# Keeping the residual with tokens on the partitions in a two-layer hybrid decoder trunk

### Which function is being tuned?

```python
mod = silu(c) @ w_ada + b_ada                     # 6 vectors of 1024: sh1, sc1, gt1, sh2, sc2, gt2
h = rms_norm(x, g_mix) * (1 + sc1) + sh1
q_a, k_a, v_a, q_b, k_b, v_b, gate_a, gate_b = split(h @ w_in)   # 512,128,128,512,512,512,1024,1024
q, k = rope(rms_norm(per head of 64))             # for both branches
y_a = swa(q_a, k_a, v_a, sinks) @ w_o_swa         # window of 128 keys, 8 query heads on 2 key heads
y_b = moba(q_b, k_b, v_b) @ w_o_moba              # own block of 256 keys and the top 3 of those before
x = x + gt1 * ((sigmoid(gate_a) * y_a + sigmoid(gate_b) * y_b) @ w_out)
h = rms_norm(x, g_mlp) * (1 + sc2) + sh2
x = x + gt2 * (relu(h @ w_up) ** 2 @ w_down)      # 4096 wide
```

### What does the change do?

x is kept **token-major**: a slot is 4 tiles of 128 tokens by 1024 features.
- **Ends.** x is loaded straight into its slots, and the float32 transposes of `load_x` and `store_out` are gone; each 128 by 512 piece of the output is written when the last `mlp_down` has updated it. Layer 0's x is not spilled: `c_out` reads the input again. The four rotation tables stay in memory for layer 0.
- **Norm.** ACT squares a row tile and sums it in the same instruction; a row is scaled to bfloat16 by ACT, POOL or DVE; 32 bfloat16 transposes for each block bring it feature-major, and ACT or DVE apply scale and shift as they take it out of PSUM.
- **Row products.** `c_out` and `mlp_down` take 128 tokens as the stationary operand and 512 weight columns as the moving one. The gate now varies along the free axis, so it is a row on all partitions (`gt1`, `gt2`); an update of x is two tensor-tensor instructions.
- **Gate rows.** `ada_gate` makes them for both layers: 4 loads of 1 MB, 8 matmuls of 256 columns for each, with the same column of silu(c) as all 128 stationary columns. 16 groups a layer are left for `ada_group` (8 of them for layer 0 beside the keys, from two buffers).
- **Queries.** All four blocks' queries are due ahead of attention; mixing of block s-1 is due beside attention of block s from s = 1 on.
- `mlp_up` squares straight into bfloat16.

```diff
+        sums = [sb(VB + 3808 + i * 32, (4,), F32) for i in range(3)]
+        xnb = [sb(T0 + 8192 + i * 2048, (1024,), BF16) for i in range(4)]
+        gt1 = sb(T0 + 30720, (1024,), F32)
+        gt2 = sb(T0 + 26624, (1024,), F32)
+        ytmp = [[sb(T0 + 16384, (512,), F32)], [sb(T0 + o, (512,), F32) for o in (16384, 30720, 32768)],
+                [sb(T0 + 8192 + i * 2048, (512,), F32) for i in range(4)]]
...
+        def ada_gate(l, c0, gt, bufs, half):
+            dma(gt, Raw(b_ada_d[l, c0:c0 + 1024].partition_broadcast(128)), 'sp')
+            for q in range(4):
+                wA = bufs[q % len(bufs)]
+                cols = slice(c0 + q * 256, c0 + (q + 1) * 256)
+                dma(wA, Raw(w_ada_d[l, :, cols].rearrange("(kc p) c -> p kc c", p=128)), 'pool')
+                pm = ps((256,), more=True, line='ada')
+                for k in range(8):
+                    sc = silc[:, k:k + 1]
+                    mm(pm, Raw(sc.ap.to_broadcast([128, 128]), sc.keys), wA[:, k], k == 0, k == 7)
+                g = gt[:, q * 256:(q + 1) * 256]
+                tt(g, pm, g, ALU.add)
+                if half:
+                    ts(g, g, 0.5, None, ALU.mult, engs=('dve', 'pool'), fast=2)
...
-        adab = [sb(T0 + 18176 + i * 4096, (8, 256), BF16) for i in range(3)]
+        adab = [sb(T0 + i * 4096, (8, 256), BF16) for i in range(2)]
...
         def load_x(t, after=()):
-            xi = xin[t % 8]
-            dma(xi, Raw(x_d[t * 128:(t + 1) * 128, :].rearrange("p (a b) -> p a b", b=128)), 'sp', after=after)
             s, tq = t // 4, t % 4
-            xs = xslot(s)
-            for hb in range(2):
-                pv = ps((4, 128))
-                for kk in range(4):
-                    tr(pv[:, kk], xi[:, hb * 4 + kk], identf)
-                cp(xs[:, hb * 4:hb * 4 + 4, tq * 128:(tq + 1) * 128], pv, engs=('act', 'dve'))
+            dma(xslot(s)[:, tq], Raw(x_d[t * 128:(t + 1) * 128, :]), 'sp', after=after)
...
+        def norm(s, acol, bcol, dest):
+            xs = xslot(s)
+            sm, rt = nxt('sum', sums), nxt('root', roots)
+            for tq in range(4):
+                j, q = xnb[tq], sm[:, tq:tq + 1]
+                S.add([('act', lambda e, o=j.ap, i=xs[:, tq].ap, a=q.ap: e.activation(
+                    out=o, in_=i, func=AF.Square, accum_out=a), cost('act', 1024) + 0.1)],
+                    xs[:, tq].keys, list(j.keys) + list(q.keys))
+            act(rt, sm, AF.Ln, bias=epsc, scale=1.0 / 1024)
+            act(rt, rt, AF.Exp, scale=-0.5)
...
+                S.add([('act', f_id, cost('act', 1024)), ('pool', f_ts, cost('pool', 1024)),
+                       ('dve', f_ts, cost('dve', 1024, False, 2))], list(i.keys) + list(r.keys), o.keys)
+            for kb in range(8):
+                pt = ps((512,), BF16)
+                for tq in range(4):
+                    tr(pt[:, tq * 128:(tq + 1) * 128], xnb[tq][:, kb * 128:(kb + 1) * 128], identb)
...
+                S.add([('act', f_id, cost('act', 512) + 0.09), ('dve', f_ts, cost('dve', 512))],
+                      list(pt.keys) + list(a.keys) + list(b.keys), o.keys)
...
+        def gated_sum(s, tq, hf, pd, gt, tmps):
+            js = slice(hf * 512, (hf + 1) * 512)
+            y, x = nxt('y%d' % len(tmps), tmps), xslot(s)[:, tq, js]
+            tt(y, pd, gt[:, js], ALU.mult)
+            tt(x, x, y, ALU.add, engs=('dve', 'pool'))
...
+            for tq in range(4):
+                for hf in range(2):
+                    p5 = ps((512,), line='c')
+                    for k in range(8):
+                        mm(p5, mx[:, k, tq * 128:(tq + 1) * 128], w['out'][hf][:, k], k == 0, k == 7)
+                    gated_sum(s, tq, hf, p5, gt1, tmps)
...
+        def mlp_down(l, s, dn, u, tmps, last):
+            for tq in range(4):
+                t = s * 4 + tq
+                for hf in range(2):
+                    pd = ps((512,), line='mlp')
+                    for f in range(8):
+                        mm(pd, u[:, f, tq * 128:(tq + 1) * 128], dn[hf][:, f], f == 0, f == 7)
+                    gated_sum(s, tq, hf, pd, gt2, tmps)
+                    if last:
...
+                        dma(Raw(out_d[t * 128:(t + 1) * 128, js], [key]), xslot(s)[:, tq, js], 'sp',
+                            key='xo%d' % (t % 4))
...
-            if l == 0:
-                for s in range(NS):
-                    spill(0, s)
...
-            for s in range(2):
+            for s in range(NS):
                 i0 = len(S.ops)
                 q_stage(l, s, W1)
-                S.window(i0, T + 68.0 + 19.0 * s, T + 87.0 + 19.0 * s)
+                S.window(i0, T + 68.0 + 18.0 * s, T + 86.0 + 18.0 * s)
+                if s == 2:
+                    i0 = len(S.ops)
+                    ada_gate(l, 2048, gt1, [sb(T0 + 8192 + i * 4096, (8, 256), BF16) for i in range(2)], True)
+                    S.window(i0, T + 100.0, T + 136.0)
             pool_banks[0] = [(6,), (7,)]
-            for s in range(2, NS):
-                i0 = len(S.ops)
-                q_stage(l, s, W1)
-                S.window(i0, T + 40.0 + 33.0 * s, T + 73.0 + 33.0 * s)
             WC = load_c(l, T + 60.0)
-            at_t = [(106, 130), (130, 175), (175, 245), (245, 400)]
-            c_t = [(230, 290), (290, 345), (345, 400), (400, 428)]
+            at_t = [(138, 160), (160, 240), (240, 320), (320, 400)]
+            c_t = [(165, 240), (240, 320), (320, 400), (400, 428)]
...
+            c_window(ada_gate, 430, 456, l, 5120, gt2, adam, False)
```

More of the change, by code:

```diff
@@ L1154, in build_program @@
[L1154 to L1175 removed]
+                act(u[:, f], pu, AF.Square)
@@ new lines, in mlp_up @@
+                stt(u[:, f], pu, 0.0, u[:, f], ALU.is_gt, ALU.mult)
+        outkeys = []
+        def mlp_down(l, s, dn, u, tmps, last):
+            for tq in range(4):
+                t = s * 4 + tq
[5 more added lines that the diff above has]
+                    if last:
+                        js = slice(hf * 512, (hf + 1) * 512)
+                        key = 'out%d_%d' % (t, hf)
+                        outkeys.append(key)
+                        dma(Raw(out_d[t * 128:(t + 1) * 128, js], [key]), xslot(s)[:, tq, js], 'sp',
+                            key='xo%d' % (t % 4))
@@ L1227, in build_program @@
                 i0 = len(S.ops)
-                norm(s, A2(l), modv(l)[:, 24:32], h2(s), range(8))
+                norm(s, A2(l), modv(l)[:, 24:32], h2(s))
                 S.window(i0, T - 56.0 + 28.0 * s, T - 36.0 + 28.0 * s)
@@ L1243, in build_program @@
                     i0 = len(S.ops)
-                    mlp_down(l, s, MW[1], u)
+                    mlp_down(l, s, MW[1], u, ytmp[min(g, 1) + 1], g == 3 and l == L - 1)
                     S.window(i0, T + 14.0, T + 28.0)
```

233 lines of the change are left out of this document (74 added, 159 removed).

### What did one profiled run look like?

One profiled execution on the slowest core, in us unless ns is written; L12 is line 12 of the kernel. 1 busy time (PEld: TensorE's weight loads), 2 busy tenths in 40 slices (PEclk: granted clock), 3 DMA queues, 4 the chain that ended last, 5 costly groups with the idle time before them and its releaser, 6 DMA issues.

```text
span 2359.0 us, 32786 instructions; the slowest of 8 cores (2344.1 to 2359.0 us)
## 1 busy us (share of the span) xinstructions
PE 2129.2 (90%) x11381; PEld 908.2 (38%) x11604; DVE 1129.8 (48%) x1962; ACT 1081.0 (46%) x1606; POOL 236.3 (10%) x223
## 2 busy tenths in 40 slices
PE   2577888989999999999998788898999999999998
PEld 2333333223334444444443333322333444444454
DVE  3386875342234544444447787625223554444433
ACT  3354687855464421111127578786446341111122
POOL 1121410000001011000005140000000100000000
PEclk9888899999999999999999899999999999999999
DMA  9943716010106747464311120600001733140002
GB/s 203 222 99 48 104 20 108 1 37 1 37 28 117 107 57 97 56 96 56 79 76 59 25 57 14 95 1 36 1 36 37 121 59 46 27 69 4 1 36 108
DMA packets 114176, 146.13 MB, mean 62 GB/s; under 512 B 3680, under 2 KB 102240, under 8 KB 110944
## 3 DMA queue, kind: packets, MB, share of 16 engines
q0 software_dynamic: 101200, 85.14, 25.5%
q1 hardware_dynamic: 12816, 58.88, 7.2%
HBM read 201.87 MB, written 27.26 MB: 97 GB/s over the span
## 4 chain that ended last, share of the span: by engine, by line
PE 82%; ACT 5%; issue 4%; DMA 3%; DVE 3%; another core or an unknown queue 2%; SPq 0%; POOL 0%; ACTq 0%; DVEq 0%; POOLq 0%
PE PS L613 81%; ACT SB L639 4%; DMA SB<-x 2%; DMA SB<-w_ada 1%; DVE SB L644 1%; DVE SB L670 1%; PE PS L621 1%; ACT L639 1%; SPq L697 0%; DVE SB L684 0%; ACT SB L910 0%; POOL SB L913 0%; ACT SB L895 0%; DVE SB L660 0%
## 5 line engine op out<-in xcount | busy, mean ns | idle before, releaser
L613 PE MATMUL PS<-SB 128*128 128x512 bf16 (+7 forms) x11109 | 2101.1, 359 | 194.6 <-ACT SB L639 48.1
L613 PEld LDWEIGHTS PS<-SB 128*128 128x128 bf16 (+2 forms) x11332 | 869.3, 99 | 1400.8 <-issue 621.2
L639 ACT ACTIVATE SB<-PS 128x512 f32<-128x512 f32 (+4 forms) x902 | 645.3, 733 | 984.0 <-PE PS L613 962.5
L670 DVE SCALAR_TENSOR_TENSOR SB<-PS,SB 128x512 bf16<-128x512 f32 (+1 forms) x680 | 493.8, 727 | 592.9 <-ACT SB L639 327.3
L644 DVE TENSOR_TENSOR SB<-SB 128x256 bf16<-128x256 bf16 (+5 forms) x418 | 236.1, 580 | 124.7 <-ACT SB L639 109.5
L644 DVE TENSOR_TENSOR SB<-PS,SB 128x512 f32<-128x512 f32 (+3 forms) x241 | 141.9, 595 | 136.6 <-ACT SB L639 68.2
L670 DVE SCALAR_TENSOR_TENSOR SB<-SB,PS 128x512 f32<-128x512 f32 x128 | 87.6, 687 | 244.1 <-PE PS L613 195.4
L639 ACT ACTIVATE SB<-SB 128x512 f32<-128x512 f32 (+1 forms) x226 | 137.3, 626 | 18.6 <-DVE SB L660 7.6
L670 DVE SCALAR_TENSOR_TENSOR SB<-SB 128x512 f32<-128x512 f32 x148 | 114.8, 788 | 31.2 <-ACT SB L639 13.9
L644 POOL TENSOR_TENSOR SB<-SB 128x512 bf16<-128x512 f32 (+1 forms) x60 | 79.9, 1338 | 386.7 <-DVE SB L670 244.7
L639 ACT ACTIVATE SB<-PS,SB 128x512 f32<-128x512 f32 x120 | 82.1, 686 | 34.0 <-PE PS L613 33.5
(11 more groups left out here) (22 smaller groups left out, 201.0 us busy)
## 6 DMA issues: line engine op xcount, KB each, us to landing
SB<-w_ada POOLq DMA_DIRECT2D x48, 512.0 KB, 6.6
SB<-w_in POOLq DMA_DIRECT2D x16, 1024.0 KB, 14.0
xsp<-SB SPq DMA_DIRECT2D x8, 2048.0 KB, 8.0
SB<-xsp SPq DMA_DIRECT2D x16, 1024.0 KB, 6.6
SB<-w_up POOLq DMA_DIRECT2D x16, 1024.0 KB, 10.7
SB<-w_down POOLq DMA_DIRECT2D x16, 1024.0 KB, 16.1
SB<-x SPq DMA_DIRECT2D x16, 512.0 KB, 20.0
out<-SB SPq DMA_DIRECT2D x12, 512.0 KB, 4.4
```

The costliest lines, as they stand in the source:

```text
L613: ins = e.matmul(o.ap, l_.ap, rr.ap, start=a, stop=b)
L639: S.add([('act', lambda e, o=out, i=in_: e.activation(out=o.ap, in_=i.ap, func=func, **kw), d)], r, out.keys, tab=TABS.get(func))
L670: S.add([('dve', lambda e, o=out, x=in0, y=in1: e.scalar_tensor_tensor(out=o.ap, in0=x.ap, scalar=a, in1=y.ap, op0=op0, op1=op1), cost('dv ...
```

### How fast was the old version?

| | |
|---|---|
| three runs | median 2364.17 us (2362.38 to 2666.84) |
| the profiled execution | 2360.58 us; its slowest core's span 2359.0 us |
| spans of the eight cores | 2344.1 to 2359.0 us |
| TensorE (PE) | busy 2129.2 us, 90% of the span |
| VectorE (DVE), ScalarE (ACT), GpSimd (POOL) | 1129.8, 1081.0 and 236.3 us |

### What was expected?

It took the kernel as bound by PE's matmul count in the MLP, elsewhere by what stands in PE's fixed order ahead of ready work. Terms summed to -92 us, a span of 2267; forecast 2272 us, range 2205 to 2335.

### Did it help?

The kernel now needs 4.6% less time.

The changed kernel takes **2255.57 us** (median of 4 runs, 2253.44 to 2357.74; the highest is an execution in which one die ran at a lower clock; the ratios here leave such executions out, and the one trace below that is of such an execution is read on a core of the other die). Against 2364.1 us before, that is a ratio of **0.954** (95% interval 0.9519 to 0.9562). The profiled execution took 2254.29 us, and its slowest core is core 4.

A forecast was written before the change was run, and what follows sets the result against it.

The forecast's parts named there:

- Start of layer 0: Layer 0, 70 to 278 us: late group moved behind block 0's keys, spills gone, shorter norm, higher clock; -60 us (-80 to -16).
- Queries ahead: Attention of both layers: mixing as filler from the first block on brings PE from 86% to 97% busy; -36 us (-56 to 0).
- ACT tables: ACT, mostly in attention: 26 more table loads of 1.283 us, most of them hidden; +10 us (0 to +33).
- Norm on PE: Norms: 128 matmuls leave (-27.6 us), 512 bfloat16 transposes come at 0.07 us each (36 us); +8 us (-9 to +28).
- The rival in which each holds PE for as long as it lasts: Norm transposes: 512 at 0.218 us each take 112 us of PE, not 36; 2348 us, chance 3%.
- Keys of layer 1: Layer 1's keys: shorter norm chain, some 8 us of hole staying at the MLP's end; -10 us (-24 to +10).
- Outputs: Last MLP and end: 96 float32 transposes leave (-10 us); about 5 us instead of 12 after PE's last product (-7).
- Modulation: Modulation on PE: 256 one-column matmuls leave (-9 us), 128 of 256 columns come (+14); +5 us (-4 to +19).
- gate columns: PE's waits for `w_ada`: 16 gate loads come, 8 groups go beside layer 0's keys; +8 us (0 to +40).
- DVE taking over: Keys and queries: DVE can't do better than 80% busy and becomes the bound; 2317 us, chance 8%.
- the gate rival: Mixing and MLP: PE waits 5.8 us for each of 16 gate and 8 group loads; 2403 us, chance 6%.
- seven of 16: Argument against PE waiting for gate columns: only seven of 16 loads were waited for before, mostly while DMA engines were full.

### Why was the prediction right, and where it was not?

**Start of layer 0 (-60): right in size, the causes shared out wrongly.** In the prediction's own measure (70 us to the end of the queries, less the 34.6 us of those that moved) 208 us became 152, and 10 us more came ahead of it (the first key product at 60.8, not 70.5). The prediction started from the 19.48 us of one group. In the kernel before, the runs show the order of the groups worth 12 us and the spills 40 of the keys' 76.8, by a mechanism that it named only for that load: four writes of 2 MB while the DMA engines are full hold up the loads beside and behind them (x lands after 20.1 us with them, 13.9 without). The low clock went with the holes: 0.87 in 103 to 275 us, 1.00 from 91 to 236 now.

**Queries ahead (-36): the step that failed, mis-sized.** It took the 97% of 1640 to 1824 us for what 1394 to 1640 would become with mixing spread over all blocks. But mixing is a fixed amount of filler: spread over three blocks it leaves PE busy 90, 95 and 94% (1379 to 1475, 1475 to 1600, 1600 to 1733; the prediction's own sign was above 93% in block 1), and block 0, whose filler the queries had been, at 28.3 of 38 us and a clock of 0.69. PE's idle time in attention of layer 1 fell from 40.9 us (1394 to 1824, three rows) to 32.4 (1341 to 1733): 8.5 us, where the step needed 18. The queries themselves got slower: four blocks took 75.4 us in layer 1 (1265.5 to 1340.9), where the 34.6 us for two make 69; DVE, 97% busy there, is the likely bound, which no run tested. The run with two blocks back in attention gives 10 us for both layers, net of 22 table loads (62 in that run), so an estimated 20 before them (22 at 0.47 us), in place of 36. For attention of block 0 the step had taken 10 us a layer off; the run with block 3's queries beside it gives 8.7 and 10.5 back. So the cost that the prediction left out is the filler that leaves block 0.

**ACT tables (+10): right.** 26 loads as counted, and an estimated 12 us of path by the mean price in the run without them. The Trainium skill, "ScalarE: Activation LUTs" (Table sets: the hidden batching unit), says to batch such calls by the set of functions that one load brings, and the new order does the opposite. The figure of some 2.7 us that it puts beside a load is made up, by the same page of the Trainium skill (What ACT_TABLE_LOAD costs), of 1283 ns for the load and 1380 for a drain. The trace agrees on the load, 1.283 us in each of 84, and shows no drain behind it: a load at 1402.53 us is followed by the next instruction at 1403.83.

**Norm on PE (+8), transposes at 0.07: right in kind.** They cost 0.06 between two matmuls, and 0.06 each in a full stage on most cores (up to 0.10). The rival in which each holds PE for as long as it lasts (0.218 us) is out. The 275 ns of the Trainium skill, "TensorE: Matmul & The Clock Gate", Part 4 (PE-mode transpose), is not what a transpose costs here between other matmuls; the trace has 0.06 us from a transpose to what follows.

**Keys of layer 1 (-10): too small.** The stretch lost 23.7 us, at the prediction's far end: the norm's chain of 8 multiplications is off the path, 22.8 us a block with the transposes in it. The hole of 8 us at the boundary was there as predicted (4.58 us behind DVE's scaling, and around it), and the run with other memory for the scaled rows confirms its cause.

**Outputs (-10 and -7): right**, -8.6 with the other edits of that MLP, and -7.0.

**Modulation (+5) and gate columns (+8): not taken apart.** 48 gate matmuls stand between a layer's keys and its MLP, and at the forecast's 0.11 us they would be an estimated 5 of the 5.7 and 7.9 us by which those stretches grew with the queries where they were; no run took them out. The waits for gate columns were small; the largest in the MLP of layer 0 is on the slowest core, and four of the eight cores have none there (timeline of PE, changed kernel, core 4):

```profile
726.04 1.86 PE L612 MATMUL PS<-SB 128*128 128x256 bf16 x8 [5.07 <-DMA SB<-w_ada]
```

**Of the rivals,** DVE taking over came half true: 97 and 98% while queries run, above the 95% that the prediction had set as a sign of being wrong, though for keys and queries, and over both it is 92% (91 to 236 us) and 90% (1175 to 1341). In layer 1 the queries took some 6 us more than at the old pace, and keys ran at 85% (76.9 of 91 us). PE's waits for `w_ada` stayed at 28.7 us, below the 40 of the gate rival. Its "seven of 16" is a misreading: two of the seven waits before are for layer 0's first groups (11.08 and 15.40 us), so five of those 16 waited.

The sum was 14 us of span too high: the start and layer 1's keys gave 19 more than their terms, the queries ahead with their tables 16 less than theirs, and the rest, some 11, is left for the small terms (norm, modulation and gate waits, put at 21 together), which no run took apart. That the forecast was off by 0.7% alone is partly luck: a miss of 16 us one way met 30 the other.

### What carries over to other kernels?

A transfer that nobody waits for is not free while the queue is full: price a spill by what stands behind it on the DMA engines, not by who reads it. Before work is moved ahead, look at what it covers where it stands: filler is a fixed amount, and keeping one block's queries beside the attention that had nothing else was worth 19 to 24 us in the stretches it touched. Where an engine changes tables between two streams of work, count the interleavings as a cost of the new order.
